# Fixed PSUM banks behind the first experts, and the convolution's transposes tile by tile

**Profiler page.** How to read it: one execution, slowest core, us unless ns; L and a number is a source line. 1 busy time by engine, 2 the same in 40 slices (tenths; PEclk the granted TensorE clock), 3 DMA queues, 4 the chain that set the end, 5 groups by cost and what they waited for, 6 DMA issues and landing times.

```text
span 2957.6 us, 32708 instructions
## 1 busy us (share of the span) xinstructions
PE 2730.9 (92%) x13724; PEld 1797.5 (61%) x13724; DVE 1154.3 (39%) x1684; ACT 823.6 (28%) x1272; POOL 126.6 (4%) x124
## 2 busy tenths in 40 slices
PE   6998899998899979998988999999999999999998
PEld 4555444343368544433337777878778766787886
DVE  4464612111264351111226664323334577533333
ACT  2353311010032121110015424322232467532222
POOL 1210100000000110000001010000010000000000
PEclk8999899999999979999999999999999899999999
DMA  8870699999932079999992112232241300132220
GB/s 299 316 233 16 264 420 426 429 427 421 424 112 103 16 309 427 428 427 427 428 381 87 62 57 95 82 108 72 96 129 41 85 1 1 59 120 78 95 91 36
DMA packets 125651, 601.11 MB, mean 203 GB/s; under 512 B 7440, under 2 KB 12880, under 8 KB 100672
## 3 DMA queue, kind: packets, MB, share of 16 engines
q1 hardware_dynamic: 120128, 584.27, 50.0%
q0 software_dynamic: 5376, 14.75, 1.7%
HBM read 596.90 MB, written 2.10 MB: 203 GB/s over the span
## 4 chain that ended last, share of the span: by engine, by line
PE 75%; DMA 12%; DVE 8%; ACT 4%; issue 1%; POOL 0%; DVEq 0%; SPq 0%; ACTq 0%; POOLq 0%
PE psum L295 72%; DMA weight_ring<-in_w_exp_down 6%; PE psum L310 4%; ACT scratch L283 4%; DVE scratch L245 2%; DMA scratch<-in_w_exp_down 2%; DMA weight_ring<-in_w_exp_up 2%; DMA scratch<-in_w_exp_up 1%; DMA weight_ring<-in_w_mix_in 1%; DVE h L245 1%; DVE scratch L258 1%; DVE scratch L3650 0%; DVE scratch L1408 0%; DVE scratch L1826 0%; DVE scratch L278 0%
## 5 line engine op out<-in xcount | busy, mean ns | idle before, releaser
L295 PE MATMUL psum<-scratch,scratch 128*128 128x512 f32 (+12 forms) x9384 | 1882.0, 398 | 62.9 <-DVE scratch L245 21.8
L295 PEld LDWEIGHTS psum<-scratch,scratch 128*128 128x128 f32 (+3 forms) x9384 | 1380.0, 180 | 529.9 <-issue 207.2
L295 PE MATMUL psum<-weight_ring,scratch 128*64 128x512 f32 (+2 forms) x2752 | 647.5, 610 | 71.3 <-DMA weight_ring<-in_w_exp_down 27.6
L295 PEld LDWEIGHTS psum<-weight_ring,scratch 128*64 128x64 f32 (+2 forms) x2752 | 211.5, 141 | 462.7 <-issue 369.0
L283 ACT ACTIVATE scratch<-psum 128x512 f32<-128x512 f32 (+4 forms) x362 | 210.3, 581 | 999.7 <-PE psum L310 544.3
L245 DVE TENSOR_TENSOR scratch<-weight_ring,scratch 128x2048 fp32r<-128x2048 f32 (+2 forms) x110 | 241.9, 2199 | 485.3 <-ACT scratch L283 483.8
L283 ACT ACTIVATE scratch<-weight_ring 128x2048 fp32r<-128x2048 f32 (+2 forms) x122 | 218.8, 1793 | 571.8 <-PE psum L295 548.6
L245 DVE TENSOR_TENSOR scratch<-scratch,psum 128x512 f32<-128x512 f32 x92 | 63.3, 688 | 521.9 <-PE psum L295 520.4
L245 DVE TENSOR_TENSOR scratch<-scratch,scratch 128x512 fp32r<-128x512 f32 (+12 forms) x355 | 199.1, 561 | 61.5 <-ACT scratch L283 43.0
L310 PE MATMUL psum<-consts,scratch 128*128 128x128 f32 x1116 | 169.6, 294 | 55.5 <-DVE scratch L245 38.9
L310 PEld LDWEIGHTS psum<-consts,scratch 128*128 128x128 f32 x1116 | 135.0, 164 | 116.0 <-issue 48.1
(11 more groups left out here) (106 smaller groups left out, 728.1 us busy)
## 6 DMA issues: line engine op xcount, KB each, us to landing
weight_ring<-in_w_exp_gate SPq DMA_DIRECT2D x44, 2048.0 KB, 15.8
weight_ring<-in_w_exp_down SPq DMA_DIRECT2D x44, 2048.0 KB, 14.2
weight_ring<-in_w_exp_up SPq DMA_DIRECT2D x43, 2048.0 KB, 15.7
weight_ring<-in_ffn_w SPq DMA_DIRECT2D x28, 2048.0 KB, 7.8
weight_ring<-in_w_mod SPq DMA_DIRECT2D x24, 2048.0 KB, 9.5
scratch<-in_w_exp_up SPq DMA_DIRECT2D x21, 2048.0 KB, 16.1
scratch<-in_w_exp_gate SPq DMA_DIRECT2D x20, 2048.0 KB, 15.8
scratch<-in_w_exp_down SPq DMA_DIRECT2D x20, 2048.0 KB, 13.6
```

The lines of the kernel that those rows point to most:

```text
L295: ins = T.eng.matmul(out, lhsT, rhs, start=start, stop=stop)
```

**Old kernel.**

| what | before |
| --- | --- |
| median of three runs | 2962.73 us (2961.95 to 2963.7) |
| the profiled execution's own time | 2959.35 us |
| span of the profile | 2957.6 us |
| TensorE matmul busy | 2730.9 us (92%) |
| VectorE busy | 1154.3 us (39%) |
| ScalarE busy | 823.6 us (28%) |
| GpSimd busy | 126.6 us (4%) |
| mean granted TensorE clock | 0.968 |

**Computes.**

```python
def _expert_choice_ffn(u, w_router, w_g, w_u, w_d):
    ...
    gate, idx = lax.top_k(aff, cap)          # 16 experts, 64 tokens each
    xe = u[bidx, idx]
    hg = jnp.einsum('becd,edf->becf', xe, w_g)
    hu = jnp.einsum('becd,edf->becf', xe, w_u)
    ye = jnp.einsum('becf,efd->becd', jax.nn.silu(hg) * hu, w_d) * gate[..., None].astype(u.dtype)
    return jnp.zeros_like(u).at[bidx, idx].add(ye)

def _post_norm(h, branch, g, b):
    return _layer_norm(DEEPNORM_ALPHA * h + branch, g, b)

def _short_conv_mixer(u, w_in, conv_w, w_out):
    b_gate, c_gate, x_in = jnp.split(u @ w_in, 3, axis=-1)
    z = lax.conv_general_dilated(c_gate * x_in, conv_w[:, None, :], ...)
    return (b_gate * z) @ w_out
```

**Change tried.** The way back's result of a tile and half gets a fixed bank: bank t for the first half and bank 4 + t for the second. The last expert's product gets bank 7. The ring's turn is not moved by takers of fixed banks. The convolution's transposes go tile by tile into the same two banks that the tile's result held: chunks 0, 2, 4, 6 into bank t and chunks 1, 3, 5, 7 into bank 4 + t. A chunk is therefore drained from four banks at once, 128 columns of each, and a bank is marked free by the drain of chunk 6 or 7. ScalarE makes the high part of the first weights ahead of the last tile's norm instead of behind it.

```diff
+        return self.take_bank(T, job, lo + at % (hi - lo), n)
+
+    def take_bank(self, T, job, i, n=1):
         for b in range(i, i + n):
             if self.holder[b] is not None:
...
     def pe(self, T):
         k = self.k
-        banks = [k.psum.take(T, (self.KEY, "turn", c)) for c in range(NC)]
         for t in range(NT):
 
             T.wait_ge(*k.at(self.before, "norm", t))
-            for c in range(NC):
-                tr(T, k, banks[c][:, t * P:(t + 1) * P], self.norm.z_of(t)[:, c * P:(c + 1) * P],
-                   *([("full", self.KEY, "turn", c)] if t == NT - 1 else []))
+            for q in range(2):
+                bank = k.psum.take_bank(T, (self.KEY, "turn", t, q), NT * q + t)
+                for i in range(4):
+                    c = 2 * i + q
+                    tr(T, k, bank[:, i * P:(i + 1) * P], self.norm.z_of(t)[:, c * P:(c + 1) * P],
+                       *([("full", self.KEY, "turn", q)] if t == NT - 1 and i == 3 else []))
...
+    def turned(self, c):
+
+        q = c % 2
+        return self.k.psum.ap[:, NT * q:NT * q + NT, c // 2 * P:(c // 2 + 1) * P]
+
+    def turned_free(self, c):
+        return [("free", self.KEY, "turn", t, c % 2) for t in range(NT)] if c // 2 == NT - 1 else []
+
+    def first_act(self, A):
+        A.wait_ge(*self.k.at("end", self.before, "pe"))
+        self.units.hi(A, 0)
+
     def act(self, A):
         k = self.k
 
-        A.wait_ge(*k.at("end", self.before, "pe"))
-        self.units.hi(A, 0)
         A.wait_ge(*k.at("conv scales"))
         for c in range(0, NC, 2):
-            A.wait_ge(*k.at("full", self.KEY, "turn", c + 1))
+            A.wait_ge(*k.at("full", self.KEY, "turn", 1))
             if c >= 4:
                 A.wait_ge(*k.at("conv u", c - 3))
-            act(A, self.tmp[:, (c + 1) % 4, :], k.psum.of((self.KEY, "turn", c + 1)), ACT.Identity,
-                ("free", self.KEY, "turn", c + 1), ("conv shifted", c + 1), scale=self.scale[:, c + 1:c + 2], bias=self.shift[:, c + 1:c + 2])
+            act(A, self.tmp[:, (c + 1) % 4, :].rearrange("p (t n) -> p t n", t=NT), self.turned(c + 1), ACT.Identity,
+                *self.turned_free(c + 1), ("conv shifted", c + 1), scale=self.scale[:, c + 1:c + 2], bias=self.shift[:, c + 1:c + 2])
...
     def shifted(self, V, c):
         k = self.k
-        V.wait_ge(*k.at("full", self.KEY, "turn", c))
+        V.wait_ge(*k.at("full", self.KEY, "turn", 0))
         if c >= 4:
             V.wait_ge(*k.at("conv u hi", c - 4))
-        ts(V, self.tmp[:, c % 4, :], k.psum.of((self.KEY, "turn", c)), self.scale[:, c:c + 1], self.shift[:, c:c + 1], ALU.mult, ALU.add,
-           ("free", self.KEY, "turn", c), ("conv shifted", c))
+        ts(V, self.tmp[:, c % 4, :].rearrange("p (t n) -> p t n", t=NT), self.turned(c), self.scale[:, c:c + 1], self.shift[:, c:c + 1],
+           ALU.mult, ALU.add, *self.turned_free(c), ("conv shifted", c))
...
+            if self.conv and t == NT - 1:
+                self.conv.first_act(A)
             self.norm.norm_act(A, t)
...
-        bank = k.psum.take(T, (key, "down", e))
+        bank = k.psum.take_bank(T, (key, "down", e), 2 * NT - 1) if e == E - 1 else k.psum.take(T, (key, "down", e))
...
-        bank = k.psum.take(T, (self.end_key, "out", t, half))
+        bank = k.psum.take_bank(T, (self.end_key, "out", t, half), NT * half + t)
```

More of the change, by code:

```diff
@@ L95, in take @@
         self.turn[ring] = at + n
-        i = lo + at % (hi - lo)
+        return self.take_bank(T, job, lo + at % (hi - lo), n)
+    def take_bank(self, T, job, i, n=1):
         for b in range(i, i + n):
```

**Estimate beforehand.** Bound by a short serial chain between first experts and convolution's first product: 3.5 us leave it, the norm comes 1.5 us later, drains 2.0 us earlier, but the product's wait makes 1.5 us lost likeliest: 2964.0 us, range 2960.0 to 2967.2.

**Effect.** About level: a run takes 0.19% more time than it did.

| what | before | after |
| --- | --- | --- |
| median of 22 runs each | 2959.45 us | 2965.17 us |
| ratio, 95% interval | | 1.0019 [1.0013, 1.0026], slower by 3.8 to 7.7 us |
| the profiled execution's own time | 2959.35 us | 2962.60 us |
| span of the profile | 2957.6 us | 2960.8 us |
| TensorE matmul busy | 2730.9 us | 2723.4 us |

One execution differs from the next by several microseconds (2954.38 to 2965.92 us before), so the two spans alone settle nothing. What can be read is the length of a short stretch that begins and ends at the same instructions in every trace.

The account below looks back on a forecast made before the run.

Parts of the forecast that it names:

- 24 of the 32 transposes can go ahead of the last norm: Ahead of the convolution: ScalarE's first drain waits for 8 transposes (1.5 us), not 26 (5.0 us); 3.5 us leave the chain.
- 1.5 us were forecast for the eight: Convolution's transposes: ScalarE's first drain now waits for 8 of them, 1.5 us, where it waited for 26, 5.0 us.
- ScalarE now makes the high part of the convolution's first weights ahead of the last tile's norm, which delays that norm by 1.5 us: ScalarE ahead of the convolution: the weights' high part (1.91 us) makes the last norm come about 1.5 us later.
- The drains of the transposes come 2.0 us earlier: Convolution's transposes: drains some 2.0 us earlier, the last ending at 845.25 instead of 847.25.
- The convolution's first product must wait for the last drain, and begins at half clock; 1.5 us are lost: Convolution: first product waits until 845.25 and ends at 850.0 to 854.8, against about 850 before; likeliest 1.5 us lost.
- The 4.8 us of the sum for the 24 matmuls at full clock: Convolution's first product: 24 matmuls take 4.8 us at full clock (10 in 2.00 us), twice that at half.
- The fixed banks remove no wait by themselves, and a bank that is still held may cost the last experts under 1 us: Last experts: fixed banks alone remove no wait; a bank still held may cost under 1 us.
- the forecast 0.2%: Whole kernel: time within 0.2% of before, chance 0.89; faster by over 0.2% 0.05, slower 0.06.

**Why the kernel became slower, and where the prediction missed it.**

The measured outcome is 0.19% slower (95% interval 0.13% to 0.26%, 3.8 to 7.7 us). Two first products that start later explain 4 to 5.6 us of it. The larger part, by the traces, is a bank that the change didn't mean to move. PSUM banks are handed out in turn from a ring of eight, and a job that gets a fixed bank no longer moves the turn on. So in the second feed-forward, 1700 us behind the edited code, the first product gets a bank that the norm ahead of it still holds: it starts 2.82 us later (7.67 us behind the start of the last norm tile's matmuls, and 4.85 before), and the next product 2.9 to 3.3 us later. In the convolution the first product starts 2.0 us later, because it waits for the last drain, and the next one 1.2 to 2.3 us later. With the second feed-forward's banks alone moved in the kernel before, it took 1.0013 times as long [1.0004, 1.0021]; with the ring's turn put back in the changed kernel, so that only the convolution's part is left, 1.0009 [1.0001, 1.0017]. With the second feed-forward's banks alone put back in the changed kernel it took 1.0014 [1.0005, 1.0022]. That interval is too wide to tell, but in its trace the start went back to 4.85 us.

Point by point:

- *24 of the 32 transposes can go ahead of the last norm.* Right. They ran right behind the experts' last matmuls in 2.78 us, and eight followed the last norm in 1.09 us. 1.5 us were forecast for the eight, at the pace of before; they got the full clock.
- *ScalarE now makes the high part of the convolution's first weights ahead of the last tile's norm, which delays that norm by 1.5 us.* Right: the norm starts 4.34 us behind that of the third tile, and 2.67 us before, so 1.67 us later.
- *The drains of the transposes come 2.0 us earlier.* Right in kind, and more. The way back, which returns the experts' results to their tokens, ends the stage ahead. ScalarE's first drain began 10.26 us behind the start of the way back's last matmul in the kernel before (839.66 less 829.40), and 7.41 us behind it in the changed one (833.70 less 826.29): 2.85 us. With the first product of the kernel before put on the bank that is drained last, and the drains unmoved, it started 17.1 us behind the way back, and 14.8 us in the changed kernel: 2.3 us won for it.
- *The convolution's first product must wait for the last drain, and begins at half clock; 1.5 us are lost.* Right. Its start went from 12.8 to 14.8 us behind the way back, and the granted clock was 0.50 to 0.53 over its first 4 us. The second product came 1.2 to 2.3 us later. Holding the bank alone, in the kernel before, put the start from 12.8 to 17.1 us: the wait costs more than the earlier drains give. The 4.8 us of the sum for the 24 matmuls at full clock were short: where the clock was 1.00 throughout, in the first feed-forward of the kernel before, they took 5.56 us.
- *The fixed banks remove no wait by themselves, and a bank that is still held may cost the last experts under 1 us.* This is the step that failed. No such wait shows in the last experts. The sum took the banks' numbers for a local matter, but taking 26 turns out of a ring of eight moves every taker behind the second experts by two banks. One of them, the second feed-forward's first product, then met the last norm tile in bank 7 instead of a free bank 1. This term, about 3 us, was missing from the sum.

The predicted time, 2964.0 us, lies 1.3 us over the three runs then at hand (2962.73 us). Over 22 runs the kernel before has 2959.45 us, 3.3 us less, and the change costs 5.7 us, 4.4 us more than that. The two errors have opposite signs and nearly cancel, so that 2965.17 us lies in the range (2960.0 to 2967.2 us) by luck: taken as a cost over 2962.73 us, the range ended at 4.5 us. The ratio, too, lies only just within the forecast 0.2%, and its interval reaches 0.26%.

What stays open: the two stretches give 4 to 5.6 us, and the times give 3.8 to 7.7 us, so up to some 3 us could lie elsewhere. Behind the second experts the traces of all kernels with the change also differ from the kernel before in three other places: they are 1.8 us shorter near 2180 us, and 1.9 and 1.5 us longer near 2290 and 2890 us. The granted clock differs there: 0.87 before and 1.00 after in the first, 1.00 before and 0.77 and 0.81 after in the two others. The banks are not the cause, for the changed kernel with the ring's turn put back shows the same; whether the change is, one trace of each kernel doesn't tell. Nor is a bank the cause in the first feed-forward, where the first product took 5.56 us until the next one in the trace before, and 7.13 to 7.18 us in the five others, three of them with the banks of before: the clock was 1.00 over its first 3.4 us in the trace before, and 0.58 in that of the changed kernel. No run takes back the early high part of the weights alone, so what the 1.67 us cost in the whole time isn't shown.

The wait itself is the kernel's own: it waits for a whole bank to be drained before TensorE writes into it, and the product writes all 512 columns of its bank. The Trainium skill's page "PSUM — Partial Sum Buffer", section "PSUM bank collisions raise a hardware error", asks for semaphores by bank and quadrant (by bank in its simple version) and not by address; no run here shows what happens without them. With four chunks in one bank, the product that takes it is tied to the last of these chunks and not to the first.

**What to carry to other kernels.**

Where buffers come from a ring, a change to who takes from it is a change to every later taker: list the bank of each job before and after, and look at each place where a product follows straight on the drains of its own inputs. Such a product should get a bank whose holder is drained first, or one that is free; otherwise chunk-by-chunk overlap is lost without any edit there. Packing the data tile by tile lets the producer start early but frees all banks late, and the consumer's start decides what that is worth. No run here tried a packing that starts early and still keeps one bank free for the consumer.

**What the runs showed of the hardware.**

In the second feed-forward a product that started with its first chunk, and met the other chunks on the way, took no more time than one that started with all its chunks ready. It took 7.00 to 7.20 us to the next product with an early start, and 7.32 to 7.72 us with a late one. The windows of the changed kernel with the bank put back, and then of the kernel before with the bank held, show a granted clock of 0.68 and 0.50 over the first 3.7 us of the early one, and of 0.50 and 0.56 over the first 4 us of the late one:

```profile
2584.30:2586.00 1.70, 1.67 (x5) 1.39 (x6) 1.43 (x5) 1.51 (x5) 0.00 (x0) 0.68 0.00 0
2586.00:2588.00 2.00, 2.00 (x6) 1.52 (x6) 1.38 (x4) 1.55 (x1) 0.00 (x0) 0.50 0.00 0
2588.00:2592.00 4.00, 4.00 (x19) 3.25 (x18) 1.93 (x1) 0.00 (x0) 0.58 (x1) 0.96 0.06 19
```

```profile
2586.00:2588.00 2.00, 1.93 (x5) 1.55 (x6) 1.45 (x2) 0.47 (x1) 0.00 (x0) 0.50 0.00 0
2588.00:2590.00 2.00, 2.00 (x7) 1.56 (x6) 0.85 (x1) 0.00 (x0) 0.59 (x1) 0.56 0.00 0
2590.00:2594.00 4.00, 4.00 (x19) 3.29 (x18) 0.00 (x0) 0.00 (x0) 0.00 (x0) 1.00 0.41 135
```

So the price of such a wait was the whole delay of the start, 2.82 us, and a little more: the next product came 2.9 to 3.3 us later.

A 128x128 transpose took 0.12 to 0.14 us at full granted clock (24 in 2.78 us, eight in 1.09 us). Before, where TensorE had stood idle for 4.28 us ahead of them and most ran at half clock, it took 0.19 us (32 in 6.15 us). In the changed kernel it had worked until 829.3 us, stood idle for 3.21 us, and still had the full clock (1.00) for the eight that followed.
